# Transposes of both norms moved from TensorE to transposing DMAs, mixer stages two steps forward

## What was changed

For all tiles but the first, stages 4 and 15 leave TensorE. SyncE issues two transposing DMAs for each norm (one per half) from `hbf` to `hP`: those of norm 1 for tile i+2 behind the last slab loads of tile i, those of norm 2 for tile i+1 at step 12. Scale and shift are then applied in place in `hP`, on 256 columns at a time: for norm 1 all eight blocks by ScalarE, for norm 2 three by ScalarE and five by VectorE. The mixer stages of tile i+1 stand two steps earlier (stage 15 one step). Both halves of norm 1 are normalized by ScalarE after step 15. The product with `w_out` takes the pooled features first.

```diff
+STAGES = {2: (4,), 3: (5,), 4: (6,), 6: (8,), 8: (10,), 9: (11,), 11: (13,), 12: (14,), 14: (15,)}
...
+        def sp_transposes(e, t, n):
+
+            for s in range(2):
+                if n == 1:
+                    e.wait_ge(S["a_h1"], 2 * t + s)
+                    if s == 0:
+
+                        if t > 1:
+                            e.wait_ge(S["p_fc1"], 16 * (t - 1))
+                        else:
+                            e.wait_ge(S["p_fold"], 8)
+                else:
+                    e.wait_ge(S["a_h2"] if s == 0 else S["d_h2"], t + 1)
+                    if s == 0:
+                        e.wait_ge(S["p_v"], 2 * t + 2)
+                e.dma_start_transpose(out=hP[:, t % 2, :, s * 128:(s + 1) * 128],
+                                      in_=hbf[:, s, :]).then_inc(S["l_tr%d" % s], 16)
...
+            if NT > 1:
+                sp_transposes(e, 1, 1)
             for i in range(NT):
...
+                    if jp == 12 and i + 1 < NT:
+                        sp_transposes(e, i + 1, 2)
...
                 sp_slab(e, 16 * i + 18)
                 sp_slab(e, 16 * i + 19)
+                if i + 2 < NT:
+                    sp_transposes(e, i + 2, 1)
...
             elif m == 5:
                 e.wait_ge(S["a_t1"], i + 1)
-                e.wait_ge(S["d_t1"], i + 1)
+                e.wait_ge(S["d_t1"], 1)
+                if i == 1:
+
+                    e.wait_ge(S["a_t2"], 1)
+                    e.wait_ge(S["d_t2"], 1)
+                elif i > 1:
+
+                    e.wait_ge(S["d_gm"], 4 * i)
...
-                    e.wait_ge(S["g_ya"], 2 * i + 2)
                     e.wait_ge(S["d_yb"], 4 * i + 4)
                 for hf in range(2):
                     if s == 1:
                         e.wait_ge(S["d_gm"], 4 * i + hf + 1)
-                    for k in range(8):
+                    if s == 0:
+                        e.wait_ge(S["d_evs"], 2 * i + hf + 1)
+                    for k in (4, 5, 6, 7, 0, 1, 2, 3):
+                        if s == 0 and hf == 0 and k == 0:
+                            e.wait_ge(S["g_ya"], 2 * i + 2)
                         ins = e.matmul(ps[:, MB[hf], :], lhsT=yT[:, k, s * 128:(s + 1) * 128],
-                                       rhs=w_out_sb[:, k, hf * 512:(hf + 1) * 512], start=(k == 0), stop=(k == 7))
+                                       rhs=w_out_sb[:, k, hf * 512:(hf + 1) * 512], start=(k == 4), stop=(k == 3))
...
                         pe_fc2(e, i, jp - 2)
                     if i + 1 < NT:
-                        pe_mix(e, i + 1, jp)
+                        for m in STAGES.get(jp, ()):
+                            if m in (5, 6, 8, 10, 11):
+                                pe_mix(e, i + 1, m)
...
+        def act_norm_h(e, i, n):
+
+            halves = range(2) if n == 1 and i > 0 else range(1)
+            r_ap = r1 if n == 1 else r2
+            e.wait_ge(S["d_r%d" % n], i + 1)
+            for s in halves:
+
+                if i == 0:
+                    if n == 2:
+                        e.wait_ge(S["p_tr"], 2)
+                elif n == 1 and i == 1:
+                    e.wait_ge(S["p_tr"], 4)
+                else:
+                    e.wait_ge(S["l_tr%d" % s], 16 * (2 * i + n - 3))
+                e.activation(out=hbf[:, s, :], in_=xs(i % 3, s), func=AF.Identity,
+                             scale=r_ap[:, s:s + 1]).then_inc(S["a_h%d" % n], 1)
+
+        def act_norm_t(e, i, n):
+
+            gcol, shcol = (G1, SH1) if n == 1 else (G2, SH2)
+            if i == 0:
+                e.wait_ge(S["p_tr"], 2 * n - 1)
+                for k in range(8):
+                    ins = e.activation(out=hP[:, 0, k, 0:128], in_=bank_bf(MB[0])[:, k * 128:(k + 1) * 128],
+                                       func=AF.Identity, scale=mc[:, gcol + k:gcol + k + 1], bias=mc[:, shcol + k:shcol + k + 1])
+            else:
+                for s in range(2):
+                    e.wait_ge(S["l_tr%d" % s], 16 * (2 * i + n - 2))
+                for k in range(8 if n == 1 else 3):
+                    ins = e.activation(out=hP[:, i % 2, k, :], in_=hP[:, i % 2, k, :], func=AF.Identity,
+                                       scale=mc[:, gcol + k:gcol + k + 1], bias=mc[:, shcol + k:shcol + k + 1])
+            ins.then_inc(S["a_t%d" % n], 1)
...
-                    if i + 1 < NT and (jp > 1 or i == 0):
-                        act_mix(e, i + 1, jp)
-                    if jp == 12 and i + 2 < NT:
+                    if i + 1 < NT:
+                        for m in STAGES.get(jp, ()):
+                            act_mix(e, i + 1, m)
+                    if jp == 13 and i + 2 < NT:
                         act_mix(e, i + 2, 1)
+                if i + 2 < NT:
+                    act_mix(e, i + 2, 3)
                 e.wait_ge(S["p_fc2"], 16 * i + 16)
...
+        def dve_norm_t(e, i, n):
+            gcol, shcol = (G1, SH1) if n == 1 else (G2, SH2)
+            if i == 0:
+                e.wait_ge(S["p_tr"], 2 * n)
+                for k in range(8):
+                    ins = e.tensor_scalar(out=hP[:, 0, k, 128:256], in0=bank_bf(MB[1])[:, k * 128:(k + 1) * 128],
+                                          scalar1=mc[:, gcol + k:gcol + k + 1], scalar2=mc[:, shcol + k:shcol + k + 1],
+                                          op0=ALU.mult, op1=ALU.add)
+            else:
+                for s in range(2):
+                    e.wait_ge(S["l_tr%d" % s], 16 * (2 * i + n - 2))
+                for k in range(3, 8):
+                    ins = e.tensor_scalar(out=hP[:, i % 2, k, :], in0=hP[:, i % 2, k, :],
+                                          scalar1=mc[:, gcol + k:gcol + k + 1], scalar2=mc[:, shcol + k:shcol + k + 1],
+                                          op0=ALU.mult, op1=ALU.add)
+            ins.then_inc(S["d_t%d" % n], 1)
```

More of the change, by code:

```diff
@@ L48 @@
     "l_fc1_0", "l_fc1_1", "l_fc1_2", "l_fc1_3",
-    "l_wa0", "l_wa1", "l_wa2", "l_wa3", "l_wa4", "l_wa5", "l_wa6", "l_wa7", "l_wa8", "l_ba0", "l_ba1", "l_x0", "l_x1", "l_x2", "st_x0", "st_x1", "st_x2",
+    "l_wa0", "l_wa1", "l_wa2", "l_wa3", "l_wa4", "l_wa5", "l_wa6", "l_wa7", "l_wa8", "l_ba0", "l_ba1", "l_tr0", "l_tr1", "l_x0", "l_x1", "l_x2", "st_x0", "st_x1", "st_x2",
     "f2p0", "f2p1", "f2p2", "f2p3", "f2w0", "f2w1", "f2w2", "f2w3", "f2r0", "f2r1", "f2r2", "f2r3",
@@ L358, in gpsimd_program, with pe_transposes @@
                     if i + 1 < NT:
-                        pool_mix(e, i + 1, jp)
+                        for m in STAGES.get(jp, ()):
+                            pool_mix(e, i + 1, m)
                 pool_slab(e, 16 * i + 18)
                 pool_slab(e, 16 * i + 19)
-        def pe_transposes(e, n, act_h, dve_h, act_t, dve_t, i):
+        def pe_transposes(e, n):
             for s in range(2):
-                e.wait_ge(S[act_h] if s == 0 else S[dve_h], i + 1)
-                if n == 1 and i > 0:
-                    e.wait_ge(S["a_t2"] if s == 0 else S["d_t2"], i)
+                e.wait_ge(S["a_h%d" % n] if s == 0 else S["d_h%d" % n], 1)
                 if n == 2:
-                    e.wait_ge(S["d_gm"], 4 * i + 4)
+                    e.wait_ge(S["d_gm"], 4)
                 for k in range(8):
@@ L380, in pe_mix @@
             if m == 4:
-                pe_transposes(e, 1, "a_h1", "d_h1", "a_t1", "d_t1", i)
+                pe_transposes(e, 1)
             elif m == 5:
                 e.wait_ge(S["a_t1"], i + 1)
-                e.wait_ge(S["d_t1"], i + 1)
+                e.wait_ge(S["d_t1"], 1)
[4 more added lines that the diff above has]
+                    e.wait_ge(S["d_gm"], 4 * i)
                 for gp_ in range(2):
@@ L423, in pe_mix @@
                         e.wait_ge(S["d_gm"], 4 * i + hf + 1)
-                    for k in range(8):
+                    if s == 0:
[3 more added lines that the diff above has]
+                            e.wait_ge(S["g_ya"], 2 * i + 2)
                         ins = e.matmul(ps[:, MB[hf], :], lhsT=yT[:, k, s * 128:(s + 1) * 128],
-                                       rhs=w_out_sb[:, k, hf * 512:(hf + 1) * 512], start=(k == 0), stop=(k == 7))
+                                       rhs=w_out_sb[:, k, hf * 512:(hf + 1) * 512], start=(k == 4), stop=(k == 3))
                     ins.then_inc(S["p_o"], 1)
             elif m == 15:
-                pe_transposes(e, 2, "a_h2", "d_h2", "a_t2", "d_t2", i)
+                pe_transposes(e, 2)
         def pe_fc2(e, i, jp):
@@ L592, in act_mix @@
             elif m == 3:
-                act_norm_h(e, i, "d_r1", r1, "a_h1")
+                act_norm_h(e, i, 1)
             elif m == 4:
-                act_norm_t(e, i, 1, G1, SH1, "a_t1")
+                act_norm_t(e, i, 1)
             elif m == 5:
@@ L640, in act_mix @@
                         e.wait_ge(S["a_sq2"], 2 * i + 1)
-                    elif i + 1 < NT:
-                        e.wait_ge(S["a_sq1"], 2 * i + (4 if i > 0 else 2))
```

(37 more changed lines are left out.)

## What the kernel has to compute

```python
h = rms_norm(x, norm1_pre) * (1.0 + scale1) + shift1
z = h @ w_in                                             # 1024 -> 1536
y_a = spatial_gating(z[..., : 2 * D_A], ...)             # u * (w_causal @ layer_norm(v)), chunks of 128 tokens
y_b = multiscale_pool(z[..., 2 * D_A:], ...)             # trailing means over 2, 4, 8, 16 tokens minus the token, then w_pool
mix = jnp.concatenate([y_a, y_b], axis=-1) @ w_out       # 1024 -> 1024
x = x + gate1 * rms_norm(mix, norm1_post)
h = rms_norm(x, norm2_pre) * (1.0 + scale2) + shift2
f = jnp.square(jax.nn.relu(h @ w_fc1)) @ w_fc2           # 1024 -> 4096 -> 1024
x = x + gate2 * rms_norm(f, norm2_post)
```

## The kernel as it stood

| | |
|---|---|
| median of 3 runs (lowest to highest) | 1391.18 us (1388.69 to 1392.12) |
| the profiled execution's own time | 1387.95 us |
| span of the profiled core (cores: 1369.9 to 1386.0) | 1385.8 us |
| TensorE matmuls busy | 96% of the span |
| VectorE, ScalarE, GpSimd busy | 50%, 37%, 26% |
| DMA, mean over the steady slices | 30 to 60% busy |
| TensorE in the chain that ended last | 93% of the span |

### Its profile

The page is one execution under the profiler, slowest core; times in us unless marked ns, Lnnn a source line. Parts: engine busy times, 40 slices in busy tenths (PEclk is TensorE's granted clock), DMA queues, the critical chain, the costliest instruction groups (busy, mean ns, idle before and its releaser), DMA issues.

```text
span 1385.8 us, 27161 instructions; the slowest of 8 cores (1369.9 to 1386.0 us)
## 1 busy us (share of the span) xinstructions
PE 1330.2 (96%) x8930; PEld 881.4 (64%) x9074; DVE 688.5 (50%) x1895; ACT 514.3 (37%) x1123; POOL 356.0 (26%) x360
## 2 busy tenths in 40 slices
PE   4899799999999999999999999999999999999996
PEld 1364466676767676767667676767676666767664
DVE  1243113746555564556465555556465646555421
ACT  0111022535344343525353534434352535353321
POOL 1001033343333322222222222232222222212231
PEclk9888778999999999999999999999999999999998
DMA  9999976898879486634445453535353443443353
GB/s 217 294 291 229 205 128 107 140 173 150 192 154 203 119 195 150 193 125 139 151 122 158 132 153 121 168 108 153 124 179 122 140 152 122 154 136 122 118 175 105
DMA packets 89756, 219.05 MB, mean 158 GB/s; under 512 B 5906, under 2 KB 6162, under 8 KB 85780
## 3 DMA queue, kind: packets, MB, share of 16 engines
q1 hardware_dynamic: 72180, 174.16, 39.7%
q0 software_dynamic: 17440, 43.16, 20.3%
HBM read 235.29 MB, written 25.17 MB: 188 GB/s over the span
## 4 chain that ended last, share of the span: by engine, by line
PE 93%; DMA 4%; issue 1%; DVE 1%; SPq 0%; DVEq 0%; ACT 0%; ACTq 0%
PE ps L558 32%; PE ps L445 31%; PE ps L425 8%; PE ps L399 4%; PE ps L389 4%; PE ps L405 4%; PE ps L472 4%; DMA fc_sb<-wada 3%; PE ps L374 2%; PE ps L466 2%; DMA xb<-wada 1%; PE ps L485 1%; PE ps L413 1%; PE ps L468 0%; DVE xb L964 0%
## 5 line engine op out<-in xcount | busy, mean ns | idle before, releaser
L558 PE MATMUL ps<-hP,fc_sb 128*128 128x256 bf16 x4096 | 487.4, 274 | 0.9 <-DVE gp L850 0.9
L445 PE MATMUL ps<-fc2buf,hid 128*128 128x512 bf16 x1936 | 467.6, 381 | 6.5 <-POOL hid L354 0.6
L354 POOL TENSOR_TENSOR hid<-rl 128x512 bf16<-128x512 f32 x256 | 272.0, 1063 | 777.8 <-ACT rl L669 772.3
L558 PEld LDWEIGHTS ps<-hP,fc_sb 128*128 128x128 bf16 x4096 | 401.1, 98 | 86.9 <-issue 2.5
L445 PEld LDWEIGHTS ps<-fc2buf,hid 128*128 128x128 bf16 x2048 | 200.4, 98 | 192.6 <-issue 7.4
L669 ACT ACTIVATE rl<-ps 128x512 f32<-128x512 f32 x256 | 153.4, 599 | 382.9 <-PE ps L558 381.4
L579 ACT ACTIVATE hP<-ps,mc 128x128 bf16<-128x128 bf16 x256 | 93.0, 468 | 68.6 <-PE ps L374 68.6
L425 PE MATMUL ps<-w_out_sb,yT 128*128 128x512 bf16 x496 | 116.1, 383 | 1.0 <-issue 0.2
L634 ACT ACTIVATE junk<-ps 128x512 bf16<-128x512 f32 x64 | 38.2, 597 | 145.1 <-PE ps L425 145.1
L718 DVE TENSOR_SCALAR hP<-ps,mc 128x128 bf16<-128x128 bf16 x256 | 67.5, 336 | 47.1 <-PE ps L374 46.0
L472 PE MATMUL ps<-fc_sb,sm 128*1 128x256 f32 x256 | 68.7, 431 | 21.7 <-DMA fc_sb<-wada 21.7
(11 more groups left out here) (85 smaller groups left out, 1059.2 us busy)
## 6 DMA issues: line engine op xcount, KB each, us to landing
fc2buf<-fc2s SPq DMA_DIRECT2D x200, 512.0 KB, 3.8
fc2buf<-w_fc POOLq DMA_DIRECT2D x56, 512.0 KB, 8.1
fc_sb<-wada SPq DMA_DIRECT2D x22, 1024.0 KB, 34.2
xb<-x SPq DMA_DIRECT2D x16, 1024.0 KB, 8.0
out<-xb SPq DMA_DIRECT2D x32, 512.0 KB, 6.1
fc_sb<-w_fc POOLq DMA_DIRECT2D x4, 2048.0 KB, 22.2
fc2s<-fc2buf SPq DMA_DIRECT2D x16, 512.0 KB, 6.8
w_in_sb<-w_in POOLq DMA_DIRECT2D x2, 1024.0 KB, 39.8
```

Source lines behind the costliest of these rows:

```text
L354: e.tensor_tensor(out=hid[:, jp % 3, :], in0=rl[:, jp % 2, :], in1=rl[:, jp % 2, :], op=ALU.mult).then_inc(S["g_hid"], 1)
L445: ins = e.matmul(ps[:, 2 * s + hf, :], lhsT=hid[:, jp % 3, jj * T + s * 128:jj * T + (s + 1) * 128], rhs=fc2buf[:, sl, jj, hf * 512:(hf + ...
L558: ins = e.matmul(ps[:, FB[jp % 2], jj * T:(jj + 1) * T], lhsT=fc1_sb[:, fc1_home(jp // 4), k, (j % 8) * 128:(j % 8 + 1) * 128], rhs=h2T[:, ...
```

## A guess before measuring

The prediction took TensorE, its matmuls busy 96% of the span, to bound the kernel where the change acts. It summed 1391.2 - 26.7 + 4 = about 1368 us, with a range of 1360 to 1420 us.

## Timing with the edit

Slower: a run takes 4.8% more time than it did.

The kernel got slower: 1455.12 us median (1450.74 to 1463.06, four runs) against 1389.97 us (1388.69 to 1392.12) for the kernel before; ratio 1.0475, 95% interval 1.0396 to 1.0554. The profiled execution took 1454.33 us; its slowest core, core 5, has a span of 1452.7 us.

The account below looks back on a forecast made before the run.

Parts of the forecast that it names:

- The gain removed from TensorE: TensorE's transposes in 15 tiles: two blocks of 0.89 us each leave its path, 30 x 0.89 = 26.7 us.
- If the transposes come near that, they fit: Both norms' transposing DMAs: landing near a plain 512 KB slab's 3.8 us, they fit windows of about 6.5 us.
- 4 us of stalls in all: Allowance of 4 us for tiles late behind a queued slab and mixer stages meeting VectorE's end of the previous tile.
- The window of 6.5 us for norm 1: Slab buffer freed to first w_in product: six half steps, 10.4 us, less some 4 for scaling, leave about 6.5.
- The rival: Two transposing DMAs take 9 us, stalling TensorE 2.5 us in some 30 places: 75 us, about 1439; slower had chance 0.32.
- The shifted stages: Mixer stages meet VectorE's end of the previous tile earlier; covered, with late tiles, by the 4 us allowance.

Follow-up runs that it names:

- The two edits together: Changed kernel with tiles 1 to 5 transposed by TensorE and norm 1's transposes issued ahead of two slab loads: 1389.92 us, 0.9969 of the kernel before.

## Looking back

### Why the prediction was wrong

**The main cause.** The change put transposing DMAs beside GpSimd's software-queue loads of fc2 (float32 slabs from HBM), which run in the first five of the 16 tile periods (a period is the time from the first fc1 matmul of one tile to that of the next), and there they land too late. In the later tiles a 256 KB transpose landed in 3.2 us at best; in the first three periods, where 11 to 15 of 16 slabs come by the software queue, the profiled core's took 6.8 to 28.2 us. TensorE, which needs their result, stood still for up to 23.8 us at a time, and the first five periods took 446 us instead of 385 (medians of eight cores). With the software queue emptied from tile 1 on, the second and third period fell from 93.5 and 89.9 us to 79.6 and 74.9. With the software queue loading in every tile the changed kernel took 1689 us, while the kernel before under the same loads took 1391 us. With the transposes of those tiles given back to TensorE, the five periods took 387.5 us.

**The gain removed from TensorE: right.** The prediction took 0.89 us for each of 30 blocks of transposes, 26.7 us. With the transposes of norm 1 issued ahead of two slab loads, a later tile takes 73.37 us instead of the 75.15 of the kernel before: 1.78 us, exactly two blocks.

**The step that failed: "If the transposes come near that, they fit".** "That" was the 3.8 us in which a plain 512 KB slab lands, a median over 200 slabs, 173 of them in the later tiles. The prediction carried it to all tiles and allowed 4 us of stalls in all. In the later tiles it was near enough: the pair of norm 2, issued with nothing ahead of it, landed 4.5 to 6.4 us after its issue and made TensorE wait not once on the profiled core. In the early periods it was not. In place of the 4 us the runs show about 89 (medians of the eight cores): the first five periods took 61.6 us more although 8.9 us of work had gone from them, 70.5 us in all, and 18.1 us were lost in the ten later ones (752.0 us, where the pair of norm 1 issued earlier gave 733.9). With 1391.2 - 26.7 that comes to 1453 us, against 1455 measured. The profile before held the warning: the software queue used a fifth of the DMA engines' time over the whole span, all of it before the middle, its slabs took 8.1 us to land, and the five plain slabs that were loaded beside it in the third period took 5.1 us (median) instead of 3.8. A landing time has to be read from the stretch where the new transfer will run.

**The window of 6.5 us for norm 1: about 1 us too wide.** The prediction put the first product with w_in six half steps behind the slab buffer that comes free, took some 4 us off for scaling, and kept 6.5 us for the pair of transposes. The scaling took 4.06 us, as said. (A half step by its rows is 1.75 us, not 1.74; that changes nothing.) But in the first later tile TensorE was ready 10.7 us behind the tile's start (642.8 less 632.1), the pair was issued 0.9 us behind it, and 4.5 us lay between its landing and the product: 5.3 us were left. With slab loads next to it in SyncE's queue the pair took 6.1 to 8.1 us from issue to landing (7.4 in that tile). So TensorE waited 0.8 to 3 us per tile before that product, and the whole later gain of 18 us went back through this wait. With the pair issued ahead of the two slab loads the wait was gone.

**The rival: right in kind, wrong in place.** The prediction's strongest rival was that the small pieces make the pair slow everywhere: 2.5 us of stall in 30 places, 75 us, 1439 us in all. On the profiled core eight waits in the first periods came to 63 us, and ten of 0.8 to 3 us in the later tiles to 14. That the rival's total lies within 16 us of the measured time is luck.

**The granted clock was not in the sum.** In the first five periods of the profiled core TensorE was idle for 64.0 us (465.5 us of windows less 401.46 busy), 63 more than before, but its busy time also grew, from 384.65 to 401.46 us, for 8.9 us less work (ten blocks of transposes at 0.89 us). So 25.7 us are matmuls at a lower clock: the granted clock of these periods is 0.73, 0.90, 0.92, 0.96 and 0.99, against 0.89 and then 1.00 before. One place in TensorE's timeline and, last, the same 8 matmuls undisturbed:

```profile
289.06 3.57 PE L479 MATMUL ps<-fc2buf,hid 128*128 128x512 bf16 x8 [8.69 <-POOL hid L380]
...
564.10 1.89 PE L479 MATMUL ps<-fc2buf,hid 128*128 128x512 bf16 x8
```

After 8.69 us of idle time eight matmuls take 3.57 us instead of 1.89; the granted clock from 289 to 292.5 us was 0.50, the lower of the two levels (1.2 GHz). So a stall of TensorE was paid for twice.

Not all of the 25.7 us is the price of stalls. Between 210 and 280 us core 5 was granted 0.81, and so were three other cores of the changed kernel; in the kernel before six of the eight cores were granted 0.81 between 75 and 160 us, so that this also happens without the transposing DMAs. Core 3 had none of it in either kernel: there the first five periods took 437.7 us instead of 383.2, TensorE was idle 53.5 us longer, and its busy time grew by 1.0 us for 8.9 us less work. By this core, stalls of 53.5 us cost 9.9 us more in slower matmuls, about a fifth.

**The shifted stages: harmless here.** The prediction allowed for stages that meet VectorE's end of the previous tile. In the changed kernel TensorE never waited for that on the profiled core. Only where the transposes of the first tiles went back to TensorE, and with them half of norm 1's scaling to VectorE, did waits of 1.5 to 2.1 us per tile appear.

**What stays open.** Which property of the loads delays the transposes (the load on the DMA engines, the software queue's packets, or its traffic to HBM) was not separated. The DMA share of a whole stretch does not tell it: the kernel before, with all slabs on the software queue, ran at 0.93 without harm to TensorE, and the transposes were late at 0.70 to 0.85. In the short window of one late pair (264 to 287 us) the share (the summed time of the packets against that of 16 engines) was 1.19 at 106 GB/s, against 0.87 at 215 GB/s for a pair in a later tile (697 to 704 us): the packets took longer and moved less. The page DMA: Bandwidth & Descriptors of the Trainium skill (Queues, rings and completion order) says that each DMA engine takes turns between the queues that have work for it, a packet at a time. That agrees in direction with the late landings, but no run here shows the turns.

### What to carry to other kernels

Work that moves from a saturated engine to a DMA comes onto the critical path with its landing time, and that time must be read in the stretch where the queues are fullest, not from a median over the run. Moving work only in the stretch where its new place is free, and issuing it ahead of bulk transfers that have slack, keeps the gain of a stage; here that gave 1.78 us per tile in the later tiles. The two edits together still took 1389.9 us against 1392.7 for the kernel before, no measurable difference. On cores with a mean granted clock of 0.98 or more they gained 13.5 us, on those with 0.96 to 0.98 only 6.2, and the slowest core was nearly always one of the latter. Count a stall of TensorE as its length plus the slower matmuls after it, here about a fifth more.

### What the runs showed of the hardware

Beside the software queue, transposing DMAs suffered more than plain ones. In period 1 of the changed kernel (the second period) a plain 512 KB slab on the same hardware queue took 8.4 us to land (one slab), and in period 2 the median was 6.4, against 3.8 to 4.4 us in the later tiles. The transposes, of half the size, took 11.8 and 11.7 us (median), against 3.9 to 5.4. From the packets of the trace: a transpose is written in 256-byte pieces, about 1,000 of them; between 265 and 286 us these took 83 ns each on average (median 24.5), between 698 and 703 us 23 ns (median 18), so most of the delay is in the slowest tenth of them. SyncE's issuing instruction itself, 1.2 us at least, was held for up to 23.2 us in the first period.

The Trainium skill (Advanced Engine Details and Errata, X-Bar Transpose (TRN2)) says that transpose DMAs are as fast as regular ones. Here the best 256 KB transpose landed in 3.2 us, while the median slab of twice the size landed in 3.8 us before the change; beside software-queue loads the measured gap is far wider, and the measurement decides.
